# State-space outputs: scanned states copied into contiguous buffers four iterations ahead, the next phase's maps loaded behind the eighth product

### What is the reference?

```python
def _s5_bidirectional(u, lam_re, lam_im, log_dt, b_re, b_im, c_re, c_im, d_skip):
    ...
    for direction, reverse in ((0, False), (1, True)):
        ...
        bu = jnp.einsum('sbgh,gph->sbgp', u_c, b_bar)
        a = jnp.broadcast_to(lam_bar, (seq, 1, SSM_GROUPS, SSM_STATE))
        _, h = lax.associative_scan(_diag_scan_op, (a, bu), reverse=reverse, axis=0)
        y = y + jnp.real(jnp.einsum('sbgp,ghp->sbgh', h, c))
    y = y + d_skip.astype(jnp.float32).reshape(SSM_GROUPS, SSM_GROUP_CH) * u_t
    return y.transpose(1, 0, 2, 3).reshape(bsz, seq, SSM_WIDTH).astype(u.dtype)
```

### Which lines change?

Each pair's states are copied into a contiguous buffer ahead of their products: ScalarE takes the forward direction, VectorE the backward one, each real and imaginary part of 256 chunks (128 x 512 elements). The first four pairs are copied at the start of the phase, pair n+4 behind the first PSUM copy of iteration n. Eight pairs use the four slots of one buffer (`S["beside"]`), eight those of another (`S["shared"]`, over the inputs `U` of the first eight pairs). The products read the buffer instead of `X`, behind two new waits. `S["beside"]` is where the maps of the next phase are loaded, so their loads now wait for the eighth product.

```diff
--- before.py
+++ after.py
@@ -3334,14 +3334,29 @@
         ident = sb("ident52", [P, P])
         yT = [on_stage(S["stage"], GS * P + n * 2 * CHUNKS, 2 * CHUNKS).rearrange("p (g c) -> p g c", g=2) for n in range(2)]
 
+        def states_of(n):
+
+            home, at = (S["beside"], n) if n < 8 else (S["shared"], n - 8)
+            words = 4 * CHUNKS
+            return home[:, at % 4 * words:(at % 4 + 1) * words].rearrange("p (d r c) -> p d r c", d=2, r=2)
+
         PS = [ctx.enter_context(nc.psum_tensor(f"PO{n}", [P, BANK], F32)) for n in range(8)]
         parts = len(OUT_PARTS)
-        names = """ident_ready y_ps yt_act yt_dve yt_ps y_act y_dve pool_chain""".split()
+        names = """ident_ready y_ps xs_act xs_dve yt_act yt_dve yt_ps y_act y_dve pool_chain""".split()
         s = {n: sem("t_" + n) for n in names}
         part_in = [sem(f"t_part_in{n}") for n in range(parts)]
         ctx.enter_context(nc.allow_non_contiguous_dma(reason="a part of the groups' tables"))
         ctx.callback(clear_semaphores, nc, {**s, **{f"part{n}": x for n, x in enumerate(part_in)}})
         block = ctx.enter_context(nc.Block())
+
+        def close_states(eng, n, d):
+
+
+            dst = states_of(n)[:, d, :, :]
+            src = X[:, d:d + CHUNKS, :, d * QS + n].rearrange("p c r -> p r c")
+            if d == 0:
+                return eng.activation(dst, src, ACT.Copy)
+            return eng.tensor_copy(dst, src)
 
         def turned_back(eng, n, a):
 
@@ -3361,6 +3376,7 @@
                 gs = slice(2 * a, 2 * b)
                 sp.dma_start(toep[:, gs, :], S["toep"][:, gs, :]).then_inc(part_in[k], 16)
                 sp.dma_start(U[:, gs, :], S["u_aside"][:, gs, :]).then_inc(part_in[k], 16)
+            sp.wait_ge(s["y_ps"], 8)
             sp.dma_start(raw_glu(S), I["w_glu_2"][0].rearrange("(k p) d -> p k d", p=P)).then_inc(S["glu_in"], 16)
             for k in range(2):
                 sp.dma_start(raw_out_early(S)[:, k, :], I["w_out_2"][0, k * P:(k + 1) * P, :]).then_inc(S["out_in0"], 16)
@@ -3374,11 +3390,15 @@
 
         @block.scalar
         def _(act):
+            for n in range(4):
+                close_states(act, n, 0).then_inc(s["xs_act"], 1)
             for n in range(QS):
                 act.wait_ge(s["y_ps"], n + 1)
                 if n > 1:
                     act.wait_ge(s["yt_ps"], n - 1)
                 act.activation(yT[n % 2][:, 0, :], PS[2 * (n % 2)][:, 0:CHUNKS], ACT.Copy).then_inc(s["yt_act"], 1)
+                if n + 4 < QS:
+                    close_states(act, n + 4, 0).then_inc(s["xs_act"], 1)
                 if n > 0:
                     act.wait_ge(s["yt_ps"], n)
                     turned_back(act, n - 1, 0).then_inc(s["y_act"], 1)
@@ -3387,11 +3407,15 @@
 
         @block.vector
         def _(dve):
+            for n in range(4):
+                close_states(dve, n, 1).then_inc(s["xs_dve"], 1)
             for n in range(QS):
                 dve.wait_ge(s["y_ps"], n + 1)
                 if n > 1:
                     dve.wait_ge(s["yt_ps"], n - 1)
                 dve.tensor_copy(yT[n % 2][:, 1, :], PS[2 * (n % 2) + 1][:, 0:CHUNKS]).then_inc(s["yt_dve"], 1)
+                if n + 4 < QS:
+                    close_states(dve, n + 4, 1).then_inc(s["xs_dve"], 1)
                 if n > 0:
                     dve.wait_ge(s["yt_ps"], n)
                     turned_back(dve, n - 1, 1).then_inc(s["y_dve"], 1)
@@ -3423,12 +3447,14 @@
                 out = [PS[2 * (n % 2) + g2][:, 0:CHUNKS] for g2 in range(2)]
                 for g2 in range(2):
                     pe.matmul(out[g2], toep[:, 2 * n + g2, :], U[:, 2 * n + g2, :], start=True, stop=False)
+                pe.wait_ge(s["xs_act"], n + 1)
+                pe.wait_ge(s["xs_dve"], n + 1)
                 for d in range(2):
                     q = d * QS + n
                     for r in range(2):
                         for g2 in range(2):
                             hp = slice(NS * g2, NS * g2 + NS)
-                            mm = pe.matmul(out[g2], G[hp, q, r, (1 - d) * GC:(1 - d + T) * GC], X[hp, d:d + CHUNKS, r, q],
+                            mm = pe.matmul(out[g2], G[hp, q, r, (1 - d) * GC:(1 - d + T) * GC], states_of(n)[hp, d, r, :],
                                            start=False, stop=(d == 1 and r == 1))
                 mm.then_inc(s["y_ps"], 1)
                 if n > 0:
```

### Where does the old version spend its time?

The page is one execution under the profiler, slowest core; times in us unless marked ns, Lnnn a source line. Parts: engine busy times, 40 slices in busy tenths (PEclk is TensorE's granted clock), DMA queues, the critical chain, the costliest instruction groups (busy, mean ns, idle before and its releaser), DMA issues. The chain is left out here.

```text
span 5183.7 us, 79875 instructions
## 1 busy us (share of the span) xinstructions
PE 4973.6 (96%) x25324; PEld 3446.5 (66%) x25718; DVE 3416.6 (66%) x6792; ACT 2420.6 (47%) x3847; POOL 631.3 (12%) x857
## 2 busy tenths in 40 slices
PE   7999999899999999999999999989999899999899
PEld 4666666566666666666666666656666677777466
DVE  5445444577777777777777777775557666666277
ACT  4222222445454545555555555543333567777254
POOL 0000000100000000000000000011110099600000
PEclk9999999899999999999999999999999999999999
DMA  8777777756464657766777777744442500000333
GB/s 279 255 234 250 235 251 226 243 164 220 160 225 165 214 177 236 240 232 231 237 231 235 246 243 238 240 168 139 142 145 89 182 7 7 7 9 7 139 117 105
DMA packets 426720, 929.39 MB, mean 179 GB/s; under 512 B 60640, under 2 KB 77472, under 8 KB 425760
## 3 DMA queue, kind: packets, MB, share of 16 engines
q1 hardware_dynamic: 364144, 766.01, 45.1%
q10 hardware_dynamic: 35328, 87.57, 5.0%
q0 software_dynamic: 27072, 73.49, 4.3%
HBM read 777.25 MB, written 151.78 MB: 179 GB/s over the span
## 5 line engine op out<-in xcount | busy, mean ns | idle before, releaser
L1493 DVE TENSOR_TENSOR w_lo_gate<-stage,w_hi 128x1024 bf16<-128x1024 f32 (+1 forms) x800 | 929.5, 1179 | 209.7 <-ACT w_hi L1333 151.9
L1333 ACT ACTIVATE w_hi<-stage 128x1024 fp32r<-128x1024 f32 (+1 forms) x800 | 790.0, 1016 | 531.2 <-PE GU L1135 286.0
L1132 PE MATMUL GU<-w_hi,x_hl 128*128 128x512 f32 x2048 | 852.9, 416 | 6.4 <-DVE w_lo_gate L1493 3.2
L1133 PE MATMUL GU<-w_hi,x_hl 128*128 128x512 f32 x2048 | 804.2, 393 | 0.0
L1135 PE MATMUL GU<-w_lo_gate,x_bf 128*128 128x512 bf16 x1920 | 479.9, 380 | 7.8
L1132 PEld LDWEIGHTS GU<-w_hi,x_hl 128*128 128x128 f32 x2048 | 387.5, 189 | 117.1 <-issue 19.6
L1132 PE MATMUL Y<-w_hi,a_hl 128*128 128x512 f32 x1024 | 455.1, 444 | 0.7 <-DVE a_hl L1504 0.7
L1133 PEld LDWEIGHTS GU<-w_hi,x_hl 128*128 128x128 f32 x2048 | 387.8, 189 | 77.1
L1133 PE MATMUL Y<-w_hi,a_hl 128*128 128x512 f32 x1024 | 401.9, 392 | 0.0
L1135 PEld LDWEIGHTS GU<-w_lo_gate,x_bf 128*128 128x128 bf16 x2048 | 174.6, 98 | 251.0 <-issue 85.0
L1339 ACT ACTIVATE h<-pre 128x256 f32<-128x256 f32 (+1 forms) x304 | 132.1, 435 | 388.6 <-DVE pre L1521 383.5
(11 more groups left out here) (658 smaller groups left out, 9834.0 us busy)
## 6 DMA issues: line engine op xcount, KB each, us to landing
stage<-in_expert_w_gate_up_dram SPq DMA_DIRECT2D x512, 512.0 KB, 5.1
stage<-in_expert_w_down_dram SPq DMA_DIRECT2D x224, 512.0 KB, 6.4
stage<-w_in_lo SPq DMA_DIRECT2D x150, 512.0 KB, 5.5
stage<-in_w_out_dram SPq DMA_DIRECT2D x67, 512.0 KB, 4.6
expert_rows<-zero_y SPq DMA_DIRECT2D x64, 512.0 KB, 6.7
stage<-w_out_rows SPq DMA_DIRECT2D x64, 512.0 KB, 5.4
b_gu<-in_expert_b_gate_up_dram ACTq DMA_DIRECT2D x128, 256.0 KB, 4.4
expert_rows<-h ACTq DMA_DIRECT2D x64, 512.0 KB, 3.3
```

The source lines that it names most:

```text
L1132: pe.matmul(out, high(k), w_high(k), start=(k == first), stop=False)
L1133: pe.matmul(out, low(k), w_high(k), start=False, stop=False)
L1333: act.activation(w_hi[:, c, ks, :], staged, ACT.Copy).then_inc(s["hi_done"], 1)
L1493: dve.tensor_tensor(w_lo[:, c, ks, :], staged, w_hi[:, c, ks, :], ALU.subtract).then_inc(s["lo_done"], 1)
```

### What were the times without the change?

| | us |
|---|---|
| time, median of 3 runs | 5185.73 |
| profiled execution: its span | 5183.7 |
| TensorE busy, whole span | 4973.6 |
| first product of the phase starts at | 4826.4 |
| last copy of the phase starts at | 4910.1 |

### What was predicted before the run?

The prediction took TensorE to bound the stage, slowed by the strided read of the states. Fifteen iterations saving about 25.5 us, less 1.5 us for new waits, gave 5161.5 us, 8 in 10 between 5156 and 5171.

### What happened to the run time?

Run time went down by 0.5%.

| | before | after |
|---|---|---|
| time, median of 4 runs each, us | 5184.39 (5182.36 to 5188.04) | 5159.6 (5154.01 to 5161.56) |
| ratio to the kernel before | | 0.995, 95% interval 0.9939 to 0.9962 |
| span of the profiled execution, us | 5183.7 | 5158.4 |
| first product of the phase starts at, us | 4826.4 | 4827.2 |
| last copy of the phase starts at, us | 4910.1 | 4886.1 |

What follows compares the result with a forecast made beforehand.

Steps and rivals of the forecast that it cites:

- The stage is TensorE's, and the state products are its largest part: In the stage, TensorE sets the time: 256 records on scanned states keep it busy 59.4 of some 82 us.
- The strided read costs half of the state products' time, and splitting the rows does not cost: State products: contiguous states take 0.218 us a pair, eight pairs 1.75 us instead of some 3.46, saving 1.7 us per iteration.
- The rival: State products: paired rows, not the stride, set 0.43 us; nothing gained, about 3 us lost, 5189 us; no separate chance given.
- The first two iterations save almost nothing, fifteen save 25.5 us: Phase start: first iteration at half clock, second waiting for tables, count almost nothing; fifteen iterations save about 25.5 us.
- The new waits cost 0.1 us an iteration, 1.5 us in all: New waits on TensorE before the state products: estimated 0.1 us an iteration, giving back 1.5 us.
- The copies stay hidden: ScalarE and VectorE: a 1.13 us copy plus two old copies of 0.38 us makes 1.9 of 3.4 us; both keep up.
- The maps land in time: Loads for the next phase: 2 MB go out at about 4857 us, landing well before the stage ends at about 4885 us.

### Why was the prediction right, and where it was off?

**The cause is the step of the moving operand**, the operand that streams through TensorE, here the scanned states. With nothing changed but the addresses, so that a state product reads 256 neighbouring words of the same tile in place of words 256 bytes apart, the kernel fell from 5178.2 us to 5153.5 us, by as much as with the whole change (5184.39 us to 5159.6 us). With the whole change in place but the old read it took 5179.65 us, against 5178.2 us for the kernel before on that chip.

The forecast was 5161.5 us, 24.2 us under the time before; measured were 5159.6 us and a fall of 24.8 us. The mechanism was right. Two terms of the sum were not: what the second iteration saves, and what the new waits cost.

- *The stage is TensorE's, and the state products are its largest part.* Right: they fell from 59.4 to 33.7 us of busy time, and the phase shrank by as much.
- *The strided read costs half of the state products' time, and splitting the rows does not cost.* Right. The size came from pairs of records with contiguous 256 columns elsewhere in the same trace, 0.218 us a pair, so 1.75 us for the eight pairs of an iteration (each of its eight products on the states leaves two records), against eight times 0.43 us = 3.46 us with the old read. Whole blocks of eight pairs took 0.24 us more than that before (3.70 us) and 0.25 us more after (2.00 us); this cancels, and the saving was 1.70 us, with 1.7 us forecast. The iteration fell from 5.09 to 3.38 us, with 3.4 us forecast. The rival, that two products on the two halves of the rows share one stream at 0.43 us a pair, fell: the rows are split as before, and a pair takes 2.00 / 8 = 0.25 us. The Trainium skill, "TensorE: Matmul & The Clock Gate", Part 3, says that tiles on different row groups run concurrently. The trace agrees: a pair takes no longer than one record of 256 columns on all 128 rows, of which four take 1.03 us.
- *The first two iterations save almost nothing, fifteen save 25.5 us.* The first half was wrong for the second iteration, and the two halves don't fit: the phase has 16 iterations, so two without a gain leave fourteen, or 23.8 us. The first iteration did save nothing: its eight pairs took 3.77 us at a granted clock of 0.52, against 3.81 us before at 0.51. The second one saved its full share: its eight pairs took 2.00 us against 3.71 us, at a granted clock of 1.00 both times. Fifteen iterations thus gave 25.7 us. What was lost at the start lay ahead of the second iteration, which waited 1.54 us for its tables where it had waited 0.74 us. In the four kernels with copies this wait was 1.31 to 1.54 us, in the two without them 0.74 and 3.12 us, so its cause stays open. Besides, the first product began 0.8 us later, because the phase did, and what follows the phase was 1.1 us shorter. None of these three small terms was in the forecast, and together they cost 0.5 us.
- *The new waits cost 0.1 us an iteration, 1.5 us in all.* This term was wrong: they cost nothing that the trace shows. The idle time ahead of the weight loads is 0.33 us with and without them, and with copies and waits but the old read the iteration stayed at 5.09 us. The terms as written add up to 5185.7 - 25.5 + 1.5 = 5161.7 us, not quite the 5161.5 us given; without the waits they would make 5160.2 us.
- *The copies stay hidden.* Right: 1.08 us on ScalarE, with 1.13 us taken from a strided write of the same size. With the two PSUM copies that is 1.8 us of an iteration of 3.38 us.
- *The maps land in time.* Right: issued at 4857.9 us, 4857 us forecast; almost all of their traffic was over near 4866.5 us, and the phase ended near 4886.5 us.

That the forecast came within 2 us is in part luck: the 1.5 us charged for the waits stood in for 0.5 us of terms left out, and the four executions of the changed kernel themselves lie between 5154.0 and 5161.6 us.

Which steps are dear the forecast had left open, since its rows held only neighbouring words and words 256 bytes apart. For eight pairs at full clock the runs gave 2.00 us for neighbouring words, 2.08 us at 8 bytes, 3.86 us at 16 bytes, 3.70 us at 256 bytes; no step between 8 and 16 bytes was run. The Trainium skill, "SBUF — State Buffer", section "Door 1: The DMA port swizzle", says that SBUF is read in lines of 16 bytes and wants two hits in a line for full bandwidth; the times at 8 and at 16 bytes agree with it. Where the same paragraph gives four fp32 words as how far one can stride for free, a step of four words took 3.86 us, and the measurement decides.

### What carries over to other kernels?

Look at how a matmul's moving operand lies in memory, not only at its size: of two kinds of records with the same 256 columns, 615 ns against some 400 ns in the same trace gave the strided one away. If other engines are idle in the stage, a copy into packed rows some iterations ahead can be free, as here, where it took 1.08 us on ScalarE and 0.60 us on VectorE of an iteration of 3.38 us. Where real and imaginary parts belong together, alternating them (8 bytes) was nearly as good as two separate rows: 2.08 against 2.00 us for the state products of an iteration. Price such a change on the stage's steady iteration; then look at each of the first iterations by itself, for what it waits for and at which clock it runs, and count how many are left.

### What did the hardware show that was not expected?

The strided read hardly followed TensorE's clock. In the first iteration the eight pairs took 3.81 us at a granted clock of 0.51 with words 256 bytes apart, and 3.70 us at 1.00. The contiguous ones took 3.77 us at 0.52 and 2.00 us at 1.00. In these runs the step cost next to nothing at half clock (1.2 GHz) and nearly a factor of two at full clock (2.4 GHz). The tables still arriving are not the reason: the second iteration's block took 2.00 us while they still came, at a DMA share of 1.06 against 0.92 in the first.

A step of 16 bytes was slightly dearer than one of 256 bytes, 3.86 against 3.70 us for eight pairs; no run here shows why. The copies are not the reason: the last three blocks have none beside them and took 3.86 and 3.87 us as well.

Two copies of the same shape, 128 x 512 words read every 256 bytes, took 1.08 us on ScalarE and 0.60 us on VectorE.
